# A causal mixer and a mixture of experts on 8 cores: router logits issued a step later, the carrying stage's updates with longer lags, the gates' running maximum as one scan, and weight conversions written as four column blocks

**Trace summary.** How to read it: one execution, slowest core, us unless ns; L and a number is a source line. 1 busy time by engine, 2 the same in 40 slices (tenths; PEclk the granted TensorE clock), 3 DMA queues, 4 the chain that set the end, 5 groups by cost and what they waited for, 6 DMA issues and landing times. The chain is left out here.

```text
span 2306.9 us, 37329 instructions; the slowest of 8 cores (2250.6 to 2306.9 us)
## 1 busy us (share of the span) xinstructions
PE 1529.5 (66%) x9874; PEld 784.0 (34%) x9874; DVE 1116.8 (48%) x2606; ACT 910.6 (39%) x1562; POOL 810.9 (35%) x1016
## 2 busy tenths in 40 slices
PE   0677777788888778887742058668868978975000
PEld 0343333444444444444421024334424434432000
DVE  1576766777776767776633112112212222222666
ACT  4566665665655655453521012122212322321222
POOL 2111111233333334333424225344535555551324
PEclk9888887998988898888966579788979998997555
DMA  7366775676667999999992697998887679785997
GB/s 186 95 141 138 172 163 130 118 144 142 138 140 114 123 139 113 119 105 123 120 116 49 118 286 207 226 243 220 200 233 214 177 179 233 208 214 188 323 322 267
DMA packets 112537, 397.10 MB, mean 172 GB/s; under 512 B 43755, under 2 KB 44804, under 8 KB 101584
## 3 DMA queue, kind: packets, MB, share of 16 engines
q0 software_dynamic: 59424, 249.49, 54.9%
q1 hardware_dynamic: 43696, 120.06, 19.5%
q10 hardware_dynamic: 9216, 25.17, 4.3%
HBM read 677.16 MB, written 159.42 MB: 363 GB/s over the span
## 5 line engine op out<-in xcount | busy, mean ns | idle before, releaser
L1517 PE MATMUL pf<-wgu,xsT 128*128 128x512 bf16 x760 | 215.8, 435 | 144.4 <-DMA wgu<-wgu_bf,woff_i 120.9
L1027 DVE SCALAR_TENSOR_TENSOR cacc<-pre,cw,cacc 128x512 f32<-128x512 f32 x288 | 216.3, 751 | 20.1
L453 PE MATMUL pf<-xT,wqk 128*128 128x512 bf16 x768 | 220.3, 439 | 1.2 <-ACT cacc L761 1.1
L1445 POOL DMA_INDIRECT wdn<-w_dn,woff_i x95 | 93.8, 987 | 310.3 <-PE pf L1543 258.8
L1564 ACT ACTIVATE eg<-pf 128x512 f32<-128x512 f32 x95 | 56.7, 597 | 358.6 <-PE pf L1517 323.7
L1569 ACT COPY xsT<-ptr 128x1024 bf16<-128x1024 bf16 x95 | 96.1, 1012 | 258.3 <-PE ptr L1506 210.3
L1657 DVE COPY hidT<-ptr 128x512 bf16<-128x512 bf16 x95 | 40.4, 425 | 315.4 <-PE ptr L1532 264.8
L1525 PE MATMUL pf<-wgu,xsT 128*128 128x512 bf16 x760 | 188.8, 393 | 0.0
L1543 PE MATMUL pf<-wdn,hidT 128*128 128x512 bf16 x760 | 181.8, 383 | 9.1 <-DVE hidT L1657 8.8
L368 POOL TENSOR_SCALAR ssx<-ssx 128x1 f32<-128x1 f32 x64 | 24.6, 385 | 420.6 <-ACT junk L748 418.6
L1517 PEld LDWEIGHTS pf<-wgu,xsT 128*128 128x128 bf16 x760 | 74.8, 106 | 273.3 <-issue 221.3
(11 more groups left out here) (261 smaller groups left out, 3265.9 us busy)
## 6 DMA issues: line engine op xcount, KB each, us to landing
wgu_bf<-w_gu POOLq DMA_DIRECT2D x128, 512.0 KB
yc<-ytok SPq DMA_DIRECT2D x64, 512.0 KB, 18.6
xb<-x_pre SPq DMA_DIRECT2D x32, 512.0 KB, 6.4
xb<-x_main SPq DMA_DIRECT2D x32, 512.0 KB, 9.1
h1b<-x_main SPq DMA_DIRECT2D x32, 512.0 KB, 17.3
h1buf<-h1b ACTq DMA_DIRECT2D x32, 512.0 KB
hp<-h1buf SPq DMA_DIRECT2D x24, 512.0 KB, 13.1
out<-hp POOLq DMA_DIRECT2D x24, 512.0 KB, 8.7
```

The lines of the kernel that those rows point to most:

```text
L453: ins = e.matmul(out=Bq[k % 2][:], lhsT=wqk[:, kc, ch * 128:(ch + 1) * 128], rhs=xT[h % 3][:, kc, :], start=(kc == 0), stop=(kc == 7))
L1027: e.scalar_tensor_tensor(out=ca[:], in0=p[:, t:t + 512], scalar=cw[:, t, ch:ch + 1], in1=ca[:], op0=ALU.mult, op1=ALU.add).then_inc(s["con ...
L1445: e.indirect_dma_start(out=wdn[t % NSTR][:], out_offset=None, in_=w_dn.ap(), in_offset=bass.IndirectOffsetOnAxis(ap=woff_i[:, b:b + 1], ax ...
L1517: ins = e.matmul(out=pf[w][:], lhsT=xsT[w][:, kc, :], rhs=wb[:, kc * 1024:kc * 1024 + 512], start=(kc == 0), stop=(kc == 7))
```

**Starting point.**

| | us |
|---|---|
| median of 3 runs | 2308.78 |
| lowest, highest | 2305.41, 2363.18 |
| the profiled execution | 2308.78 |
| its span on the slowest core (core 2) | 2306.9 |
| spans of the 8 cores | 2250.6 to 2306.9 |

**Computes.**

```
h = x + W_out [ mLSTM(xn) ++ gMLP(xn) ],  xn = RMSNorm(x), one input projection of 3080 columns
  mLSTM: q, k through a causal convolution of width 4 and silu; chunkwise with a state C (4 heads x 128 x 128),
         a normaliser n and a running maximum m:  m_new = max(m, max over the chunk) - sum of the gates
  gMLP:  blocks of 128 tokens, gelu(u) * (W_spatial @ RMSNorm(gelu(v)) + b)
y = h + MoE(RMSNorm(h)):  router logits (4 groups + 32 experts), top 1 group, top 2 of its 8 experts,
         experts of 1024 -> 512 (gate, up, silu) -> 1024
out = RMSNorm(y)
```

**Modification.** It has five parts.

1. **Logits a step later.** In the main stage `logits` of tile T-4 is issued after `gmlp_v` of step T, where tile T-3's stood at the end of the step; its place in `Bs` moves to columns 258 to 293. The VectorE evacuation moves with it, behind `state(T - 1)`. The three tiles of the drain keep the old place. `project(T, *now[1])` moves ahead of `project_out(T - 2, 1)`. ScalarE: `h_sq` of tile T-3 right behind `gelu_v` (before: of T-2 at the step's end), `state_copy` ahead of `silu_tanh`, `taps` of the second chunk ahead of `x2_copy`. VectorE: `state` ahead of `conv`.
2. **The carrying stage with longer lags.** `state(T - 2)` and the `silu_mul` of the chunk before last are the first work of VectorE's step; `keys_copy(T - 1)` is on ScalarE a step later; `project` stands ahead of `values` on TensorE.
3. **The gates' running maximum.** Twelve dependent operations on four numbers (four rounds of copy, max, subtract) become one copy, one scan with max and subtract, and one max over all four chunks. In the carrying stage `gate_sums` waits for one chunk less, and a wait for the maximum stands in `project` instead.
4. **`mix`** adds its bias with one matmul of 512 columns where it had eight of 64.
5. **The conversions** move the same bytes; the access pattern was 16 pieces of 16384 elements and is now 4 column blocks, in each 32 rows, of 2048 elements.

```diff
-GATE = ["gsb", "a_tm", "cum", "tot", "amax"] + ["mst"] * 12 + ["rwd0", "rhs_g", "rhs_d", "gb", "e0", "dn0"]
+GATE = ["gsb", "a_tm", "cum", "tot", "m_in", "amax", "m_out", "m_max", "rwd0", "rhs_g", "rhs_d", "gb", "e0", "dn0"]
...
+        def logits_of(T):
+
+            return [T - 4] if is_main(T - 4) and T <= NTA else [], [T - 3] if NTA <= T < NTA + 3 else []
+
...
-                e.dma_start(out=wgu_bf.ap()[n * 32:(n + 1) * 32, :], in_=w_gu.ap()[n * 32:(n + 1) * 32, :]).then_inc(s[f"wconv{n % 4}"], 16)
+                e.dma_start(out=wgu_bf.ap()[n * 32:(n + 1) * 32, :].rearrange("r (c x) -> c r x", c=4), in_=w_gu.ap()[n * 32:(n + 1) * 32, :].rearrange("r (c x) -> c r x", c=4)).then_inc(s[f"wconv{n % 4}"], 16)
...
+                if 0 < T < NTP and T % 4 == 1 and k % 2 == 1:
+                    e.wait_ge(s["gate"], gate_step(T // 4 + 1, "amax"))
...
-                    e.wait_ge(s["q_tap"], chunks_of(T)[0][0] + 1 if is_main(T) and chunks_of(T) else chunks_through(T))
+                    e.wait_ge(s["q_tap"], chunks_of(T)[0][0] + is_main(T) if chunks_of(T) else chunks_through(T))
...
-                    ins = e.matmul(out=Bs[:, 448:484], lhsT=xn2T[:, kc, :], rhs=wr_b[:, kc, :], start=(kc == 0), stop=(kc == 7))
+                    ins = e.matmul(out=Bs[:, 258:294], lhsT=xn2T[:, kc, :], rhs=wr_b[:, kc, :], start=(kc == 0), stop=(kc == 7))
...
+                    e.wait_ge(s["lg"], max(0, m - 3))
...
-                    e.wait_ge(s["lg"], max(0, T - NTP - 2))
...
+                e.matmul(out=Bq[1][:], lhsT=bsp_k[:], rhs=ind_k[:], start=True, stop=False)
                 for c in range(8):
-                    e.matmul(out=Bq[1][:, c * 64:(c + 1) * 64], lhsT=bsp_k[:], rhs=ind_k[:, c * 64:(c + 1) * 64], start=True, stop=False)
-                    ins = e.matmul(out=Bq[1][:, c * 64:(c + 1) * 64], lhsT=wspT[:, c, :], rhs=vn[:, c * 64:(c + 1) * 64], start=False, stop=True)
+                    ins = e.matmul(out=Bq[1][:, c * 64:(c + 1) * 64], lhsT=wspT[:, c, :], rhs=vn[:, c * 64:(c + 1) * 64], start=False, stop=(c == 7))
...
                     e.wait_ge(s["q_halo"], 1)
-                if is_main(T - 3):
-                    logits(T - 3)
                 if j == 1 and 1 <= g + 1 < NSUP:
                     gate_sums(T, g + 1)
                 if j == 2 and 1 <= g + 1 < NSUP:
@@ -697,20 +701,23 @@
             for T in range(NTP):
                 now = chunks_of(T)
                 x_transposed(T + 9)
+                project(T, *now[0])
                 values(T)
                 if T:
                     update(T - 1)
-                project(T, *now[0])
                 keys(T)
+                small(T)
                 if len(now) > 1:
                     project(T, *now[1])
-                small(T)
             for T in range(NTP, NTA + 3):
                 now = chunks_of(T)
                 if T + 9 < NTA:
                     x_transposed(T + 9)
                 if T < NTA:
                     gmlp_v(T)
+                for t in logits_of(T)[0]:
+                    logits(t)
+                if T < NTA:
                     update(T - 1)
                 if is_main(T - 1):
                     numer(T - 1)
@@ -733,11 +740,13 @@
                     scores(T)
                 if is_main(T - 3):
                     x2_transposed(T - 3)
+                if now:
+                    project(T, *now[1])
                 if is_main(T - 2):
                     project_out(T - 2, 1)
+                for t in logits_of(T)[1]:
+                    logits(t)
                 small(T)
-                if now:
-                    project(T, *now[1])
...
                 now = chunks_of(T)
+                last = chunks_of(T - 1)
                 xT_copy(T + 9)
+                if T:
+                    keys_copy(T - 1)
                 x_sq(T + 11)
-                silu_tanh(chunks_of(T - 1)[-1][0])
+                cast(T)
                 taps(*now[0])
-                keys_copy(T)
+                silu_tanh(last[-1][0])
                 if len(now) > 1:
                     silu_tanh(now[0][0])
                     taps(*now[1])
-                cast(T)
                 if T % 4 == 3:
                     episode(T // 4)
             for T in range(NTP, NTA + 3):
@@ -923,12 +934,16 @@
                 last = chunks_of(T - 1)
                 if T + 9 < NTA:
                     xT_copy(T + 9)
+                if T == NTP:
+                    keys_copy(T - 1)
                 if T < NTA:
                     gelu_v(T)
+                if is_main(T - 3):
+                    h_sq(T - 3)
+                if T < NTA:
+                    state_copy(T)
                 if last:
                     silu_tanh(last[-1][0])
-                if T < NTA:
-                    state_copy(T)
                 if is_main(T - 1):
                     w_sq(T - 1)
                 if is_main(T - 2):
@@ -946,12 +961,10 @@
                     out_gate(T)
                 if now:
                     silu_tanh(now[0][0])
+                if now:
+                    taps(*now[1])
                 if is_main(T - 3):
                     x2_copy(T - 3)
-                if is_main(T - 2):
-                    h_sq(T - 2)
-                if now:
-                    taps(*now[1])
                 if T % 4 == 3:
                     episode(T // 4)
...
+                e.tensor_copy(out=mrun[h % 2][:, 0:1], in_=mrun[(h + 1) % 2][:, 4:5]).then_inc(s["gate"], 1)
                 e.tensor_reduce(out=rw[:, 0:4], in_=sums_bank(h)[0:4, :].rearrange("p (c l) -> p c l", c=4), axis=AX.X, op=ALU.max).then_inc(s["gate"], 1)
-                n = gate_step(h, "amax")
-                for c in range(4):
-                    e.wait_ge(s["gate"], n)
-                    e.tensor_copy(out=rw[:, 12 + c:13 + c], in_=m_st[:]).then_inc(s["gate"], 1)
-                    e.tensor_tensor(out=rw[:, 8 + c:9 + c], in0=m_st[:], in1=rw[:, c:c + 1], op=ALU.max).then_inc(s["gate"], 1)
-                    e.wait_ge(s["gate"], n + 2)
-                    e.tensor_tensor(out=m_st[:], in0=rw[:, 8 + c:9 + c], in1=rw[:, 4 + c:5 + c], op=ALU.subtract).then_inc(s["gate"], 1)
-                    n += 3
-                e.wait_ge(s["gate"], n)
-                e.tensor_tensor(out=rw[:, 16:20], in0=rw[:, 12:16], in1=rw[:, 8:12], op=ALU.subtract).then_inc(s["gate"], 1)
+                e.wait_ge(s["gate"], gate_step(h, "amax"))
+                e.tensor_tensor_scan(out=mrun[h % 2][:, 1:5], data0=rw[:, 0:4], data1=rw[:, 4:8], initial=mrun[(h + 1) % 2][:, 4:5], op0=ALU.max, op1=ALU.subtract).then_inc(s["gate"], 1)
+                e.wait_ge(s["gate"], gate_step(h, "m_out"))
+                e.tensor_tensor(out=rw[:, 8:12], in0=mrun[h % 2][:, 0:4], in1=rw[:, 0:4], op=ALU.max).then_inc(s["gate"], 1)
+                e.wait_ge(s["gate"], gate_step(h, "m_max"))
...
             for T in range(NTP):
                 now = chunks_of(T)
                 last = chunks_of(T - 1)
+                if T > 1:
+                    state(T - 2)
+                if T and len(last) == 1:
+                    silu_mul(*chunks_of(T - 2)[0], (T - 1) // 4 + 1)
                 conv(*last[-1])
-                if T:
-                    state(T - 1)
                 x_norm(T + 10)
-                silu_mul(*last[-1], T // 4 + 1)
+                if len(now) > 1:
+                    silu_mul(*last[-1], T // 4 + 1)
                 values(T)
                 if len(now) > 1:
                     conv(*now[0])
@@ -1284,10 +1295,14 @@
             for T in range(NTP, NTA + 3):
                 now = chunks_of(T)
                 last = chunks_of(T - 1)
+                if T == NTP:
+                    state(T - 2)
+                if T < NTA:
+                    state(T - 1)
+                for t in logits_of(T)[0]:
+                    logits(t)
                 if last:
                     conv(*last[-1])
-                if T < NTA:
-                    state(T - 1)
                 if is_main(T - 1):
                     weigh(T - 1)
                     denominators(T - 1)
```

More of the change, by code:

```diff
@@ L138, in build @@
         Csb = sa([128, 4, 129], BF16, "Csb")
-        m_st = sa([4, 1], F32, "m_st")
         halo = sa([128, 8, 3], F32, "halo")
@@ L159, in build @@
         dec = [sa([128, 4, 4], F32, f"dec{i}") for i in range(2)]
-        rw = sa([4, 20], F32, "rw")
+        rw = sa([4, 16], F32, "rw")
+        mrun = [sa([4, 5], F32, f"mrun{i}") for i in range(2)]
         rhs8 = sa([4, 4, 8], F32, "rhs8")
@@ L355, in pool_a @@
             e.memset(C32[:], 0.0).then_inc(s["setup_pool"], 1)
-            e.memset(m_st[:], 0.0).then_inc(s["setup_pool"], 1)
+            e.memset(mrun[1][:], 0.0).then_inc(s["setup_pool"], 1)
             e.memset(halo[:], 0.0).then_inc(s["setup_pool"], 1)
@@ L1137, in logits @@
                 e.wait_ge(s["route"], max(0, NROUTE * (g - 2 - NPRE) + ROUTE.index("r_msk") + 1))
```

(2 more changed lines are left out.)

3 lines of the change are left out of this document (2 added, 1 removed).

**Estimate beforehand.** No engine was full: TensorE and VectorE took turns, waiting on each other. Gains of 77 (logits), 38 (lags) and 12 (maximum) sum to 127 us, 2308.8 to 2182 us; own range 2120 to 2240, 8 in 10 from 2115 to 2290.

**Effect.** Run time went down by 3.3%.

Faster, by less than forecast: 2240.2 us median of 12 runs (2228.8 to 2306.5) against 2327.7 for the kernel before in the same runs (2305.4 to 2380.4). A few runs of both had one die at a lower clock, and the ratio leaves them out: **0.967, 95% interval 0.963 to 0.970**. That is 3.3%, or 77 us of the profiled 2308.8; the forecast was 127 us. The profiled run took 2240.5 us.

A forecast was written before the change was run, and what follows sets the result against it.

The forecast's parts named there:

- Logits a step later: Main stage: the logits' 3.3 us wait for `mask` goes; half of 5.0 us gained, 2.5 a step, 77 us.
- a new wait: Main stage: `update` and `state` hand the same delay on; 40 us gained, 2269 us; chance 0.20.
- TensorE's floor of 19 us: Main stage: the least step TensorE's side alone would allow, 24.0 - 3.3 - 1.7 = 19.0 us.
- the ring over `update` and `state`: Main stage: with `mask` no longer late, these two pass the old delay on to TensorE; gain only 40 us; chance 0.20.
- at nothing on the path: GpSimd: issuing 128 smaller-piece conversions adds 0.42 us each, 54 us in all, costed at nothing on the path.
- The 15 us early: Conversions: estimated early landing time if only four engines serve each, eight old packets' worth per engine.
- The 24 late: Conversions: estimated later landing time in us if only four engines serve each, eight old packets' worth per engine.
- the third rival: GpSimd's `convert`: late conversions stall the roots behind it; slower, 2330 us at 35 us landing, 2445 at 40; chance 0.10.
- the 29 allowed: GpSimd: `convert(n)` waits for `n - 4`, issued 4/3 of a step before, 29 us at 21.5 us a step.
- half of VectorE's three waits: Carrying stage: gate sums 37.9, tanh 25.8 and update 13.4, together 77 us; half taken, 38 us gained.
- Loads of x or `h1b` above 40 us: Sign of error: these loads appear among VectorE's and ScalarE's waits with more than 40 us.
- conversions above 40 us: Sign of error: GpSimd waits for conversions above 40 us, where about 10.7 us in all was expected.

The follow-up runs named there:

- old pattern, scatters late: Changed kernel with conversions in 16 pieces of 16384 elements and all 64 token-number scatters issued after the last main step: 2240.0 us, 0.971.
- the scatters late: Changed kernel with all 64 token-number scatters issued after the last main step instead of two a step from the twelfth on: 2248.5 us, 0.967.
- six were in flight: Changed kernel with conversion n waiting for n - 6 instead of n - 4 (six semaphores): 2197.3 us, 0.961.
- conversions ahead: Changed kernel with 16 outermost, n - 6 wait, two conversions per carrying step and 28 instead of 60 in the last 20 main steps: 2271.3 us, 0.977.

**Why the prediction came out as it did.**

- **Total.** 77 us where 127 were forecast: faster, as said, but at the upper edge of the forecast's own range (2120 to 2240) and next to the 2245 of the rival "a new wait". By stage on the mean of cores: main 31 x 1.4 = 44 (forecast 77), carrying 35 (forecast 38 + 12 = 50); the second stage starts 82 us earlier and takes 6 us longer.
- **Logits a step later: right in mechanism, mis-sized by what I left out.** The wait went (103 to 12 us), and the second `project` is fast (107.5 us for 432 matmuls of `project` in the main stage, 134.3 before). Undisturbed the step gains 3.0 us, not the 2.5 I took. That 2.5 was half of 5.0 by choice and not by a row, and the 3.0 include `mix`, costed at 0.1 at most, whose matmuls take 0.46 us less; that the two are close is partly luck. TensorE's floor of 19 us was too high as well: it is busy 552.0 of 631 us there, 17.8 a step (old pattern, scatters late). But I used 2.5 for all 31 steps, and only the first 12 gain it (22.8 to 19.6, 3.2 us): this is the step that failed, and with it the main step of 21 to 22 us (it is 23.2). The earlier trace rows showed the landing time of loads doubled against the earlier trace rows, and I used that only for a rival and for the conversions' landing; I did not ask what had begun in between. It was the scatters, two rows a step in GpSimd's timeline, and a shorter step makes them and the conversions denser.
- **The rival "a new wait".** In place of the logits' 103 us stands `gmlp_v` for `residual`, 79.0 us. It is not the ring over `update` and `state`: 74.8 of the 79.0 lie behind 595 us, 4.2 ahead of it, and 24.2 are left in the whole stage with the scatters late. So the rival's price came near and its mechanism did not.
- **The conversions "at nothing on the path": half wrong.** The 15 us early were 17 to 21. The 24 late were 45.4 where six were in flight (median, core 2, 600 to 1000 us); with four, GpSimd's waits of up to 17.1 us put a landing past the 29 allowed, so "GpSimd should wait about as little as now, 10.7 us" failed: 152.5. This is the mechanism of the third rival, at its place. Its price failed too: without that wait (old pattern) the loads were late by as much, and the time was the same. With the wait gone because the scatters were gone, the step was the same for both patterns. GpSimd issues a conversion in 0.77 us, not the 1.0 expected.
- **The rule of the Trainium skill.** Ahead of the scatters the new pattern lands in 17.1 us against 7.4 to 9.5 in the same kernel otherwise, about twice. With short pieces and six in flight in both, it is 18.1 us with 4 outermost (500 to 600 us) and 11.5 with 16 (conversions ahead, 520 to 720 us), 1.6 times, on different chips. By the rule of the Trainium skill's page "DMA: Bandwidth & Descriptors" (How many engines (k)) the prediction's estimate was four times, so the direction agrees and the size does not. The time did not follow it: the pattern alone was 0.997.
- **Lags: 21 for 38.** I took half of VectorE's three waits. `gate_sums` gave 26 of 38 us; the tanh's gave nothing; and waits of 19.1 + 28.2 + 9.8 us stand there now, of which only the 6.7 us for x were there before. The loads of x have two causes: they are waited for 20.2 us with the new pattern alone, in the old order and with steps of 10 us, and 17.0 us in the changed kernel with the old pattern, where the step is shorter (DMA share 0.71 in the changed kernel, 0.62 before).
- **The maximum: 14 for 12**, with 0.58 us against the 0.7 worked out.
- **"Loads of x or `h1b` above 40 us" and "conversions above 40 us"** were named as signs of error. The second came true; the first did not (28.2 us for x, all in the carrying stage).

**What to carry to other kernels.**

Before a per-step gain is multiplied by the number of steps, look at the steps one by one and at landing times early and late: if they differ, find what began in between, since a shorter step makes all periodic DMA denser. A wait named in the profile (here for the conversions) may be where a shared limit shows, not what costs the time; take it away alone and see. Count small indirect writes as DMA work of their own size class, and weigh them together with the bulk traffic beside them, not each alone.

**What the runs showed of the hardware.**

- Scatters of 128 values of 4 bytes took 2.6 us each to be done when 64 followed each other, twice the issue time of 1.26 us, with the DMA engines at a share of 0.02. Beside bulk traffic, two in each step made the packets of the loads' queue 1.7 times as long (90 against 53 us of engine time for a MB), those of queue 10, ScalarE's stores, 1.4 times (58 against 42). Why inside the chip, no run here shows.
- With the DMA share at 1.00 in the carrying stage (198 to 298 us), the kernel with two conversions a step moved 154 to 160 GB/s, the one with a single one 194 to 198. Most of this is the mix: a MB of the conversions' queue cost 121 us of engine time in the second kernel and one of the loads' queue 61. At these prices the first kernel's 8.53 and 7.06 MB would have moved at about 170 GB/s (an estimate); the rest is that its packets were longer, 128 and 71 us for a MB.
